# TensorE's delta stage of a hybrid encoder layer: a loop of four iterations written out, with constant waits and no increments between waits and matmuls

## The chip, the core and the metric

The kernel runs on one core of a Trainium2 chip. The metric is the device time of one execution, in microseconds. It is the median of several runs. One further execution was recorded by the hardware profiler, and all rows below come from that one.

## What is computed

One layer of a bidirectional hybrid encoder on 512 tokens of width 1024: a token mixer (8 gated DeltaNet heads beside 8 neighbourhood-attention heads) and a mixture of 32 experts. The change touches the gated delta rule alone:

```python
def gated_delta_rule_chunked(q, k, v, g, beta):      # chunks of 64 tokens, 8 chunks
    g_cum = jnp.cumsum(g, axis=-1)
    decay = jnp.where(incl, jnp.exp(jnp.where(incl, diff, 0.0)), 0.0)
    m = jnp.where(strict, jnp.einsum("bhnid,bhnjd->bhnij", k_beta, k) * decay, 0.0)
    t_inv = lax.linalg.triangular_solve(m + eye, ...)           # inverse of a 64 x 64 triangle
    u = t_inv @ (v * beta);  w = t_inv @ (k_beta * exp(g_cum))
    attn = jnp.where(incl, jnp.einsum("bhnid,bhnjd->bhnij", q, k) * decay, 0.0)
    def step(state, xs):                                         # one step per chunk
        v_new = u_c - w_c @ state
        o_c = q_c @ state + a_c @ v_new
        state = state * exp(gl_c) + k_c.T @ v_new
```

It is done once forwards and once backwards in time, and both outputs are added. The rest of the layer (projection, convolution, attention, routing, experts) stands before and behind it.

## The kernel before

The program is a row of stages. Each stage is a block in which every engine has a written program of its own, and it ends with a barrier of all engines: the projection (to about 246 us of the profiled execution), the attention (to 301), the delta stage (302.8 to 535.7), the routing, then the experts. No scheduler moves anything; the order on an engine is the order in the code, and engines meet by semaphores.

The delta stage handles the 8 chunks as 4 iterations of two chunks, one on the "even" stream and one on the "odd" stream. Partitions 0 to 63 hold the forward direction and 64 to 127 the backward one, so one set of instructions does both. Each stream has four PSUM banks. The triangular inverse is built by doubling in five joins (`JOINS`), each with an x product, a t product and a u product; the odd stream runs three steps (`SKEW`) behind the even one, so that while ScalarE and VectorE evacuate one stream's product, TensorE does the other's.

- `per_direction` (L953 to L961) is one product: 8 heads times 2 directions, 16 fp32 matmuls of 64 x 64. The profile shows each fp32 matmul as two records, so a product is 32 records. An iteration has 36 such products.
- `scores` (L974), `on_partitions` (transposes, L986), `new_values` (L1030), `outputs` (L1042) and `decays` (L967) are the other pieces.
- `steps(it, last)` (L1060) puts the pieces of an iteration in order. Near its end it already does the even stream's decays, scores and transposes of the next iteration, unless `last`.
- The loop (L1096) runs `steps` three times from one copy of the instructions, with the iteration number in a register, so the values in its waits are computed into registers. The fourth iteration is a second, straight copy with constants.
- Ahead of each product stands `pe.sem_inc(s_turnpe, 1)` (L955, L979, L1034, L1049). Nobody waits on this semaphore. It is an instruction of its own, and the waits written ahead of it are carried by it and not by the first matmul.

VectorE (L1291), ScalarE (L1178) and GpSimd (L933) have loops over the same iterations, which the change leaves alone. The stage's DMAs are two loads at its start (L892 to L896).

Of the kernel before, what the change touches and what calls it, by code (L numbers as in the profile page):

```python
# [61 lines left out]
def constants():  # L62
# [31 lines left out]
    for delta, base in ((0, 0), (-8, 16), (-16, 48)):  # L94
        col = base + q
        c0 = np.clip(col - WIN // 2, 0, GRID_W - WIN)
        k = base + delta + np.arange(WC)
        ok = (k[None, :] >= c0[:, None]) & (k[None, :] < c0[:, None] + WIN)
        masks.append(np.where(ok, 0.0, NEG))
# [745 lines left out]
def delta(k):  # L845
# [37 lines left out]
    s_tailb = k.sem("s_tailb")  # L883
    s_zeroa = k.sem("s_zeroa")
    s_turn = k.sem("s_turn")
    s_turnpe = k.sem("s_turnpe")
    ITS = STEPS // 2

    def flat(ap):
# [5 lines left out]
    with nc.Block() as block:  # L895
# [48 lines left out]
        def _(pe):  # L944
# [7 lines left out]

            def per_direction(bank, left, right):  # L953

                pe.sem_inc(s_turnpe, 1)  # L955
                for h in range(NH):
                    for d, rows in enumerate(HALVES):
                        mm = pe.matmul(bank[rows, h * CH:(h + 1) * CH], left[rows, h, :], right(rows, h, d),  # L958
                                       start=True, stop=True)
                return mm  # L960
# [7 lines left out]
            def decays(st, it):  # L968
                pe.wait_ge(st.s["g"], it + 1)
                pe.wait_ge(st.s["newout"], it + START)  # L970
                pe.matmul(st.banks[1][:, :], k.const("after"), flat(st.g), start=True,
                          stop=True).then_inc(st.s["decay"], 1)

            def scores(st, it):  # L974

                pe.wait_ge(st.s["tokens"], it * 2 + 2)
                pe.wait_ge(st.s["state"], it + START)
                pe.wait_ge(st.s["oout"], it * 2 + START)
                pe.sem_inc(s_turnpe, 1)  # L979
                for cc in range(FC):  # L980
                    for hp, d in ((0, 0), (1, 1), (0, 1), (1, 0)):
                        c = slice(d * CH, (d + 1) * CH)
                        own = HALVES[hp]
                        mm = pe.matmul(st.banks[(2, 0)[hp]][HALVES[d], cc * P:(cc + 1) * P],
                                       st.tokens[own, 1, cc, c], st.tokens[own, 0:2, cc, c], start=True, stop=True)
                mm.then_inc(st.s["score"], 1)  # L986

            def on_partitions(st, it, i):

                if i == 0:  # L990
                    pe.wait_ge(st.s["exp"], it + 1)
                if i == 2:
                    pe.wait_ge(st.s["v"], it + 1)
                for cc in range(FC):
                    mm = pe.transpose(st.banks[(1, 3, 1)[i]][:, cc * P:(cc + 1) * P],
                                      st.tokens[:, (2, 1, 0)[i], cc, :], ident)
                mm.then_inc(st.s["tok"], 1)

            def invert(st, it, n):
                s, b = st.s, st.banks  # L1000
                if n == 0:
                    pe.wait_ge(s["u0"], it * 2 + 2)
                    per_direction(b[2], st.u, unit).then_inc(s["t0"], 1)
                    return
                j = (n - 1) // 2
                if n % 2:
                    if j == 0:
                        pe.wait_ge(s["t0out"], it + 1)
                    else:
                        pe.wait_ge(s["tjoin"], it * (JOINS - 1) + j)  # L1010
                    per_direction(b[0], st.ma[:, :, 1, :], of(st.t)).then_inc(s["x"], 1)
                    return
                pe.wait_ge(s["xout"], it * JOINS + j + 1)
                if j == 0:
                    pe.wait_ge(s["qg"], it + 1)
                else:
                    pe.wait_ge(s["ujoin"], it * JOINS + j)
                if j < JOINS - 1:
                    per_direction(b[2], st.u, of(st.x)).then_inc(s["tt"], 1)
                per_direction(b[1], st.x, of(st.u)).then_inc(s["uu"], 1)  # L1020

            def weights(st, it):
                pe.wait_ge(st.s["ujoin"], it * JOINS + JOINS)
                pe.wait_ge(st.s["kg"], it * 2 + 2)
                per_direction(st.banks[0], st.kg, of(st.u)).then_inc(st.s["w"], 1)

            def queries(st):
                per_direction(st.banks[3], st.qg, unit).then_inc(st.s["q"], 1)

            def new_values(n, it):  # L1030
                st = streams[n]
                pe.wait_ge(st.s["wout"], it + 1)
                pe.wait_ge(other[n].s["state"], it + n + START)
                pe.sem_inc(s_turnpe, 1)  # L1034
                for h in range(NH):
                    for i, (left, right) in enumerate(((st.u, st.v), (st.w, st.old))):
                        for rows in HALVES:
                            mm = pe.matmul(st.banks[1][rows, h * HD:(h + 1) * HD], left[rows, h, :], right[rows, h, :],
                                           start=(i == 0), stop=(i == 1))
                mm.then_inc(st.s["new"], 1)  # L1040

            def increment(st, it):  # L1042
                pe.wait_ge(st.s["newout"], it + 1 + START)
                per_direction(st.banks[2], st.kt, of(st.new)).then_inc(st.s["ds"], 1)

            def outputs(st, it):

                pe.wait_ge(st.s["qout"], it + 1)
                pe.sem_inc(s_turnpe, 1)  # L1049
                for cc in range(FC):  # L1050
                    for i in range(2):
                        for d, hp in ((0, 0), (1, 1), (0, 1), (1, 0)):
                            h, rows = 2 * cc + hp, HALVES[d]
                            left, right = ((st.old, st.qt[rows, h, :]), (st.new, st.ma[rows, h, 0, :]))[i]
                            mm = pe.matmul(st.banks[(0, 3)[d]][HALVES[hp], cc * CH:(cc + 1) * CH], left[rows, h, :],
                                           right, start=(i == 0), stop=(i == 1))
                mm.then_inc(st.s["o"], 1)

            def steps(it, last):
                even, odd = streams  # L1060
                for n in range(INV + SKEW):
                    if n < INV:
                        invert(even, it, n)
                    if n == 0:
                        decays(odd, it)
                        scores(odd, it)
                    if n == 1:
                        for i in range(3):
                            on_partitions(odd, it, i)
                    if n >= SKEW:  # L1070
                        invert(odd, it, n - SKEW)
                    if n == INV:
                        weights(even, it)
                    if n == INV + 1:
                        queries(even)
                new_values(0, it)
                weights(odd, it)
                increment(even, it)
                queries(odd)
                outputs(even, it)  # L1080
                if not last:
                    decays(even, it + 1)
                new_values(1, it)
                if not last:
                    scores(even, it + 1)
                increment(odd, it)
                if not last:
                    for i in range(3):
                        on_partitions(even, it + 1, i)
                outputs(odd, it)  # L1090

            decays(streams[0], 0)
            scores(streams[0], 0)
            for i in range(3):
                on_partitions(streams[0], 0, i)
            with pe.Fori(0, ITS - 1) as it:  # L1096
                steps(it, last=False)
            steps(ITS - 1, last=True)

        @block.scalar  # L1100
        def _(act):
# [986 lines left out]


STAGES = [project, attend, delta, route, experts, finish]  # L2090


# [31 lines left out]
```

## Time and profile before

| | us |
|---|---|
| median of 3 runs | 1204.52 |
| lowest and highest | 1203.43, 1208.41 |
| the profiled execution, its own time | 1201.43 |
| its span, first to last instruction | 1199.5 |
| TensorE busy | 954.8 (80% of the span) |
| TensorE busy in the delta stage | 205.2 of 232.1 |

A time in the rows is counted from the start of the span. "Idle before" in brackets is how long the engine had nothing to do ahead of the group, and what ended that. "issue" means that it waited for nothing that the profile shows.

### The profile page before, as it was taken

How to read it: one execution, taken by the hardware profiler on the slowest of the kernel's cores; microseconds unless marked ns; L12 is line 12 of the kernel's file. 1: busy time of each engine (PE TensorE's matmuls, PEld its weight loads, DVE VectorE, ACT ScalarE, POOL GpSimd, SP SyncE). 2: the span in 40 equal slices, each digit the busy share in tenths (PEclk: the TensorE clock that was granted, in tenths of full speed). 3: DMA queues.
4: the chain of work that ended last, by engine and by line, in shares of the span. 5: the costliest groups of instructions: out<-in, count | busy, mean ns of one | idle time of the engine just before them, and what ended most of it. 6: DMA issues, size and time to landing. Idle time of an engine off the chain costs nothing. (4 is left out here: it accounts for less than half of the span.)

```text
span 1199.5 us, 32364 instructions
## 1 busy us (share of the span) xinstructions
PE 954.8 (80%) x13664; PEld 622.2 (52%) x13665; DVE 446.3 (37%) x841; ACT 282.4 (24%) x544; POOL 180.6 (15%) x149
## 2 busy tenths in 40 slices
PE   3699999959897978989984976799999976676640
PEld 0577776635686868875442533455555533333220
DVE  1689736886545354632464110111111110000005
ACT  3222130237321212220031221122222221111103
POOL 0433431160302040000000000000100000000015
PEclk9899999969898989999995988899999998877875
DMA  9744345100200000009035899999697999999945
GB/s 348 279 178 151 140 158 193 53 0 2 77 4 4 4 3 4 4 18 406 1 127 224 338 407 407 407 405 407 231 391 293 404 406 407 408 408 407 407 161 208
DMA packets 83649, 266.28 MB, mean 222 GB/s; under 512 B 9392, under 2 KB 9648, under 8 KB 83312
## 3 DMA queue, kind: packets, MB, share of 16 engines
q1 hardware_dynamic: 75792, 254.74, 54.7%
q0 software_dynamic: 7776, 10.30, 2.7%
q8 instruction: 70, 1.15, 0.4%
q14 instruction: 11, 0.09, 0.0%
HBM read 256.83 MB, written 8.13 MB: 221 GB/s over the span
## 5 line engine op out<-in xcount | busy, mean ns | idle before, releaser
L1867 PE MATMUL bank<-upper 128*32 128x256 f32 x1984 | 134.8, 432 | 64.3 <-DMA upper<-in_w_up 61.0
L379 PE MATMUL bank<-parts 128*128 128x512 f32 x672 | 160.2, 397 | 9.2 <-DVE parts L571 9.2
L379 PEld LDWEIGHTS bank<-parts 128*128 128x128 f32 x672 | 126.3, 190 | 42.3 <-ACT upper L474 9.4
L1867 PEld LDWEIGHTS bank<-upper 128*32 128x32 f32 x1984 | 70.3, 124 | 126.8 <-issue 88.7
L1916 POOL DMA_DIRECT2D rows<-upper x46 | 32.1, 697 | 484.4 <-DVE upper L1972 280.7
L1850 PE MATMUL bank<-upper 128*32 128x256 f32 x1504 | 101.0, 387 | 4.6 <-DVE upper L1956 4.6
L1867 PE MATMUL bank<-lower,upper 128*32 128x256 f32 x960 | 67.2, 442 | 34.1 <-DMA lower<-in_w_up 29.3
L353 POOL TENSOR_TENSOR parts<-upper,parts 128x1024 fp32r<-128x1024 f32 x28 | 70.0, 2502 | 149.4 <-DVE parts L544 149.4
L1932 ACT ACTIVATE upper<-bank 128x128 f32<-128x128 f32 x46 | 12.8, 278 | 327.4 <-PE bank L1867 327.4
L1966 DVE TENSOR_TENSOR upper<-upper,bank 128x128 f32<-128x128 f32 x46 | 13.3, 288 | 198.3 <-ACT upper L1932 198.3
L958 PE MATMUL bank<-upper 64*64 64x64 f32 x2304 | 80.8, 219 | 4.7 <-ACT upper L1139 3.1
L958 PEld LDWEIGHTS bank<-upper 64*64 64x64 f32 x2304 | 74.8, 135 | 6.3 <-issue 5.3
L958 PE MATMUL bank<-lower 64*64 64x64 f32 x2048 | 70.3, 219 | 1.6 <-issue 0.9
L1867 PEld LDWEIGHTS bank<-lower,upper 128*32 128x32 f32 x960 | 34.9, 127 | 65.6 <-issue 50.9
L1969 DVE COPY upper<-bank 128x256 f32<-128x256 f32 x46 | 19.5, 425 | 131.0 <-PE bank L1857 131.0
L958 PEld LDWEIGHTS bank<-lower 64*64 64x64 f32 x2048 | 65.6, 135 | 3.3 <-issue 3.1
L1482 PE MATMUL bank<-upper 128*128 128x512 f32 x128 | 62.4, 639 | 4.1 <-PEq L164 2.0
L1850 PEld LDWEIGHTS bank<-upper 128*32 128x32 f32 x1504 | 44.4, 111 | 35.6 <-DVE upper L1956 4.8
L1884 PE MATMUL bank<-lower,upper 128*32 128x256 f32 x928 | 62.1, 384 | 0.0
L593 DVE SCALAR_TENSOR_TENSOR upper<-upper 128x512 f32<-128x512 f32 x48 | 60.2, 1255 | 1.7
L1932 ACT ACT_TABLE_LOAD x46 | 59.0, 1283 | 0.8
L366 PE MATMUL bank<-upper 128*32 128x512 f32 x192 | 27.3, 702 | 21.3 <-DMA upper<-in_w_ada 21.3
(296 smaller groups left out, 1145.1 us busy)
## 6 DMA issues: line engine op xcount, KB each, us to landing
lower<-in_w_down SPq DMA_DIRECT2D x22, 2048.0 KB, 24.6
upper<-in_w_up SPq DMA_DIRECT2D x21, 2048.0 KB, 23.8
upper<-in_w_gate SPq DMA_DIRECT2D x21, 2048.0 KB, 23.0
upper<-in_w_ada SPq DMA_DIRECT2D x12, 2048.0 KB, 12.0
lower<-in_w_gate SPq DMA_DIRECT2D x11, 2048.0 KB, 23.0
lower<-in_w_up SPq DMA_DIRECT2D x11, 2048.0 KB, 24.4
upper<-in_w_down SPq DMA_DIRECT2D x10, 2048.0 KB, 24.1
upper<-in_w_in SPq DMA_DIRECT2D x7, 2048.0 KB, 11.8
```

Source lines behind the costliest of these rows:

```text
L353: pool.tensor_tensor(w_low[f % 4], weights_of(f), w_high[f % 4], ALU.subtract).then_inc(k.s_split, 1)
L366: mm = pe.matmul(psA[a % 2][32 * j:32 * (j + 1), :], condpad[:, c, :], w[:, c, :], start=(c < 4), stop=(c >= 4))
L379: mm = pe.matmul(out, left, right[:, c, :], start=(c == 0 and i == 0), stop=(c == KC - 1 and i == 2))
L593: ins = dve.scalar_tensor_tensor(dst, src[:, t:t + T], w, dst, ALU.mult, ALU.add)
L958: mm = pe.matmul(bank[rows, h * CH:(h + 1) * CH], left[rows, h, :], right(rows, h, d), start=True, stop=True)
L1482: mm = pe.matmul(psY[t % 2][i][:, :], mixT[:, part * FC + c, t * P:(t + 1) * P], w_out[part][:, c, i * 512:(i + 1) * 512], start=(part == ...
L1850: mm = pe.matmul(psX[strip, 0:XQ], sel[:, t, :], h2[:, t, q * XQ:(q + 1) * XQ], start=(t == 0), stop=(t == TT - 1))
L1867: mm = pe.matmul(psGU[strip, 0:2 * HQ], xT[:, c % (XQ // P), c // (XQ // P), :], gate_up[j][:, :, c, q * HQ:(q + 1) * HQ], start=(c == 0), ...
L1884: mm = pe.matmul(psY[strip, 0:XQ], heT[:, c, :], down[j][:, c, q * XQ:(q + 1) * XQ], start=(c == 0), stop=(c == DE // P - 1))
L1916: pool.dma_start(dram["rows"][bass.ds(row, SL), :].rearrange("r (h n) -> h r n", h=NQ), y[:, bass.ds(pool.snap(here, min_val=0, max_val=XQ ...
L1932: act.activation(silu, psGU[:, 0:HQ], ACT.Silu).then_inc(s_silu, 1)
L1969: dve.tensor_copy(xT.rearrange("p a b c -> p (a b c)"), psXT[:, 0:KC * SL]).then_inc(s_xTout, 1)
```

## The change

The loop of three and the last iteration become a Python loop over four iterations, so TensorE's program of the stage holds four straight copies. Each wait has a constant value. The semaphore `s_turnpe` and its five increments are gone. With two waits or more ahead of a product, the first ones stand in an instruction of their own; the last is carried by the first matmul itself. No matmul is added, taken away or moved.

```diff
@@ -883,7 +883,6 @@
-    s_turnpe = k.sem("s_turnpe")
@@ -952,7 +951,6 @@
             def per_direction(bank, left, right):
 
-                pe.sem_inc(s_turnpe, 1)
                 for h in range(NH):
@@ -976,7 +974,6 @@
                 pe.wait_ge(st.s["oout"], it * 2 + START)
-                pe.sem_inc(s_turnpe, 1)
                 for cc in range(FC):
@@ -1031,7 +1028,6 @@
                 pe.wait_ge(other[n].s["state"], it + n + START)
-                pe.sem_inc(s_turnpe, 1)
                 for h in range(NH):
@@ -1046,7 +1042,6 @@
                 pe.wait_ge(st.s["qout"], it + 1)
-                pe.sem_inc(s_turnpe, 1)
                 for cc in range(FC):
@@ -1093,9 +1088,8 @@
-            with pe.Fori(0, ITS - 1) as it:
-                steps(it, last=False)
-            steps(ITS - 1, last=True)
+            for it in range(ITS):
+                steps(it, last=it == ITS - 1)
```

The first place is TensorE at the end of an iteration. Before, the copy that the loop runs three times ends like this (an x with a number counts matmuls of the code, 16 for one product; semaphore instructions are not listed, and ISA is here a register operation):

```order
L971 MATMUL bank<-lower,upper 128x512
L1038 MATMUL bank<-upper 64x64 x32
L976 ISA
L978 REGISTER_ALU
L984 MATMUL bank<-lower 64x128 x16
L958 MATMUL bank<-upper 64x64 x16
L995 MATMUL bank<-upper,lower 128x128 x12
L1055 MATMUL bank<-upper 64x64 x32
L1096 REGISTER_ALU
L1096 COMPARE_AND_BRANCH
L958 MATMUL bank<-upper,lower 64x64 x16
L971 MATMUL bank<-upper 128x512
```

The same place now, with its line numbers (L956 is the old L958, L969 the old L971, L981 the old L984, L992 the old L995, L1034 the old L1038, L1050 the old L1055):

```order
L969 MATMUL bank<-lower,upper 128x512
L1034 MATMUL bank<-upper 64x64 x32
L981 MATMUL bank<-lower 64x128 x16
L956 MATMUL bank<-upper 64x64 x16
L992 MATMUL bank<-upper,lower 128x128 x12
L1050 MATMUL bank<-upper 64x64 x32
L956 MATMUL bank<-upper,lower 64x64 x16
L969 MATMUL bank<-upper 128x512
L981 MATMUL bank<-upper 64x128 x16
```

The matmuls follow each other as before. The branch is gone, and so are the three register operations. This place occurs three times in the new program, and after it the next iteration's own copy follows.

The second place is the middle of an iteration on TensorE, in the joins. Before:

```order
L1010 ISA
L958 MATMUL bank<-lower 64x64 x16
L958 MATMUL bank<-upper 64x64 x16
L1013 REGISTER_ALU
L958 MATMUL bank<-lower 64x64 x32
L958 MATMUL bank<-upper 64x64 x16
L1010 REGISTER_ALU
L958 MATMUL bank<-lower 64x64 x16
```

Now:

```order
L956 MATMUL bank<-upper 64x64 x16
L956 MATMUL bank<-lower 64x64 x32
L956 MATMUL bank<-upper 64x64 x16
L956 MATMUL bank<-lower 64x64 x16
L956 MATMUL bank<-upper 64x64 x32
```

Only the register operations that made the waits' values have gone; the products alternate between the streams as before.

## Rows read from the trace of the kernel before

**Rows 1.** Busy by engine over the delta stage, with PEclk, DMA share, GB/s.

```profile
302.80:534.90 232.10, 205.20 (x6006) 187.66 (x6006) 112.56 (x167) 58.16 (x98) 32.68 (x31) 0.96 0.04 13
```

**Rows 2.** TensorE's waits in this stage: total us, times, longest.

```profile
PE bank L958 <- issue: 13.9, 10, 3.7
...
PE bank L1055 <- issue: 3.1, 3, 1.1
...
PE bank L1038 <- issue: 1.3, 2, 0.7
```

**Rows 3.** TensorE's timeline, iteration 1 to 2: start, us, what, [idle before].

```profile
363.96 1.16 PE L1055 MATMUL bank<-upper 64*64 64x64 f32 x64
368.53 0.45 PE L958 MATMUL bank<-upper,lower 64*64 64x64 f32 x3 [3.41 <-issue]
371.47 1.76 PE L958 MATMUL bank<-upper,lower 64*64 64x64 f32 x29 [2.50 <-issue]
373.17 1.99 PE L971 MATMUL bank<-upper 128*128 128x512 f32 x2
375.09 1.10 PE L984 MATMUL bank<-upper 64*64 64x128 f32 x32
```

**Rows 4.** TensorE's timeline, iteration 2 to 3.

```profile
424.94 1.16 PE L1055 MATMUL bank<-upper 64*64 64x64 f32 x64
429.81 0.45 PE L958 MATMUL bank<-upper,lower 64*64 64x64 f32 x3 [3.71 <-issue]
432.73 1.77 PE L958 MATMUL bank<-upper,lower 64*64 64x64 f32 x29 [2.48 <-issue]
...
436.43 1.10 PE L984 MATMUL bank<-upper 64*64 64x128 f32 x32
```

**Rows 5.** TensorE's timeline, iteration 3 to 4.

```profile
486.44 1.16 PE L1055 MATMUL bank<-upper 64*64 64x64 f32 x64
...
488.60 1.12 PE L971 MATMUL bank<-upper 128*128 128x512 f32 x2
489.69 1.10 PE L984 MATMUL bank<-upper 64*64 64x128 f32 x32
```

**Rows 6.** The loops' branches: engine's sequencer, ns min/median/max, first and last start.

```profile
L1096 PEldq COMPARE_BRANCH  x3: 83/3470/3767, 364.8 to 487.3; - x3
...
L1291 DVEq COMPARE_BRANCH  x3: 50/56/76, 366.3 to 488.7; - x3
```

**Rows 7.** Busy by engine just after the first taken branch; PEclk before DMA share.

```profile
368.50:373.10 4.60, 2.07 (x32) 1.89 (x32) 0.00 (x0) 0.00 (x0) 0.00 (x0) 0.50 0.01 4
```

**Rows 8.** TensorE's timeline in iteration 4: the stall inside a product.

```profile
526.13 0.86 PE L958 MATMUL bank<-upper 64*64 64x64 f32 x23 [0.40 <-issue]
```

**Rows 9.** ScalarE's and TensorE's timelines: two waits, carried by a matmul and by an increment.

```profile
362.72 0.60 ACT L1131 ACTIVATE lower<-bank 128x512 f32<-128x512 f32 x1 [1.92 <-PE bank L995]
...
363.37 0.66 PE L995 MATMUL bank<-upper,lower 128*128 128x128 f32 x4 [0.25 <-ACT lower L1131]
...
403.21 0.60 ACT L1139 ACTIVATE upper<-bank 128x512 f32<-128x512 f32 x1 [3.37 <-PE bank L958]
...
403.95 1.25 PE L958 MATMUL bank<-upper 64*64 64x64 f32 x28 [0.79 <-ACT upper L1139]
```

**Rows 10.** TensorE's timeline in iteration 4, stretches in which it doesn't idle.

```profile
509.22 2.07 PE L958 MATMUL bank<-lower 64*64 64x64 f32 x64
...
515.83 1.13 PE L958 MATMUL bank<-upper 64*64 64x64 f32 x32
...
523.42 2.08 PE L1038 MATMUL bank<-lower 64*64 64x64 f32 x64
525.29 0.45 PE L958 MATMUL bank<-upper 64*64 64x64 f32 x8
```

**Rows 11.** TensorE's timeline in iteration 1, the first join.

```profile
320.65 1.15 PE L958 MATMUL bank<-lower 64*64 64x64 f32 x32 [0.38 <-DVE lower L1239]
```

**Rows 12.** DMA queues over the stage: packets, MB, share of 16 engines.

```profile
q8 instruction: 52, 0.85, 1.5%
```

## The prediction

> **What bounds the kernel now.** I read the profile in this order. The page's chain of waits covers only the last 33 us, so it says nothing about this stage; the stages have to be taken one by one. In the delta stage the DMA engines are busy 0.04 of the time at 13 GB/s [rows 1], most of it the two loads at its start. So no transfer runs under this stage that would end at its old time if the stage got shorter. Over the stage TensorE is busy 205.20 of 232.10 us, VectorE 112.56, ScalarE 58.16, GpSimd 32.68 [rows 1]. TensorE bounds it, and what it loses is 232.1 - 205.2 = 26.9 us. The stage ends in a barrier, and the engines start the next stage together, so a microsecond off TensorE's program is a microsecond off the kernel as long as the others keep up.
>
> The list of TensorE's waits [rows 2] names the losses: 13.9 + 3.1 + 1.3 = 18.3 us of "issue", which means no engine was being waited for. The timeline shows where. At the end of iterations 1 and 2 TensorE stops for 3.41 us, does three records, and stops again for 2.50 us [rows 3]; the second time it is 3.71 and 2.48 us [rows 4]. Into iteration 4 there is no stop [rows 5]. That is the only one of the three transitions at which the loop's branch is not taken, and the branch's own record says the same: 83 ns once, 3.47 and 3.77 us otherwise [rows 6].
>
> **The taken branches.** The whole transition is measured from the start of the last L1055 group to the start of L984 of the next iteration, over the same matmuls each time:
> - 1 to 2: 375.09 - 363.96 = 11.13 us [rows 3].
> - 2 to 3: 436.43 - 424.94 = 11.49 us [rows 4].
> - 3 to 4: 489.69 - 486.44 = 3.25 us [rows 5].
>
> So the branches cost 7.88 + 8.24 = 16.12 us. That is 4 us more than the four stops (3.41 + 2.50 + 3.71 + 2.48 = 12.10 us). The rest is the clock: after the stop the granted clock is 0.50 of full, the lower level of 1.2 GHz [rows 7], and the decay matmul L971 takes 1.99 us [rows 3] where it takes 1.12 after the untaken branch [rows 5]. With four straight copies all three transitions have the form of [rows 5]. I take the full 16.12 us. Entering the loop costs nothing now (no stop is charged to it), so nothing is gained there.
>
> The Trainium skill, "Advanced Engine Details and Errata", section Control Flow Timing, puts a compare-and-branch at about 108 ns. By that figure the two branches would be worth some 0.2 us. The trace shows it for the untaken branch (83 ns) and VectorE's taken ones [rows 6], and not for TensorE's two taken ones. "Runtime: NRT & Kernel Launch", section Instruction fetch mechanics, has the rule for those: a taken branch whose target is no longer held must fetch it first. The trace agrees: the small loops of VectorE return in 50 to 76 ns.
>
> **Who keeps up at the transitions.** VectorE's branch takes at most 76 ns [rows 6], and the transition 3 to 4, where all engines run without a stop, shows TensorE waiting for nobody [rows 5]. One thing differs there: GpSimd is done by then, while at 1 to 2 and 2 to 3 it works beside VectorE. The nearest row for that is iteration 1, where TensorE then waited 0.38 us for VectorE's first join [rows 11]. The stops hid it in iterations 2 and 3. I charge 2 x 0.38 = 0.76 us. Its bounds are 0 and 1.5 us (twice as long).
>
> **The increments and what carries the waits.** Before, a wait is carried by the increment; now by the matmul. Both forms can be seen [rows 9]. The matmul's: ScalarE ends at 362.72 + 0.60 = 363.32, TensorE starts at 363.37, 0.05 us later. The increment's: 403.21 + 0.60 = 403.81, start at 403.95, 0.14 us later. That gives 0.09 us for each wait that really ends late; I count two in each iteration, 8 x 0.09 = 0.7 us. Where nothing is waited for, the seven products from 509.22 to 515.83, each with its increment, take 0.944 us each; the 64 records of L1038, with nothing between them, take 525.29 - 523.42 = 1.87 us, 0.935 for 32 [rows 10]. That leaves 0.01 us for the increment. The stage has 82 instructions that only handle semaphores where 194 ran before, so 112 less make 1.1 us. The bounds of both together are 0 and 4.5 us (0.04 us for each of 112); below nothing I see no reason, as an instruction fewer in front of the same matmul adds no work. I take 1.8 us. The register operations go as well. Iteration 4 has none, and no stop in the loop's iterations stands at one; they are in the same bounds.
>
> **The stalls inside products.** Of the 18.3 us of issue, 12.10 belong to the branches and 6.2 us are left. They stop TensorE in the middle of a product, where no wait stands. The last iteration has only one of 0.40 us [rows 8]. Instructions arrive in 52 transfers in the stage [rows 12], 232.1 / 52 = one each 4.5 us, and I read the stalls as late instructions. They stay or shift as the code's boundaries fall elsewhere. The bounds: all gone as in iteration 4, which leaves 4 x 0.4 = 1.6 us and gains 4.6 us; or half as much again, which loses 3.1 us. I take nothing, because the stall at L1055 comes three times [rows 2], once in each of iterations 1 to 3, and iteration 1 has no taken branch ahead of it.
>
> **Sum.** 16.12 - 0.76 + 1.8 + 0 = 17.2 us. The profiled execution's span of 1199.5 becomes 1182.3 us, its own time of 1201.43 becomes 1184.2. It lies 3.1 us under the median, so the median of 1204.52 becomes 1187.3. The bounds are 16.12 - 1.5 + 0 - 3.1 = 11.5 and 16.12 - 0 + 4.5 + 4.6 = 25.2 us.
>
> **Rivals.**
> 1. *Only part arrives, because another limit steps in at the transitions*: VectorE and GpSimd need the time of the stop, or the next copy's first instructions arrive late although nothing jumps. Against it stands [rows 5]; for it, that iteration 3 to 4 lacks GpSimd and that the straight stalls reach 1.1 us [rows 2]. If each of the two transitions keeps 3 to 4 us, the gain is 17.2 - 7 = 10 us: 1194.5 us.
> 2. *The issue stalls were the loop's doing too* and vanish with it: 17.2 + 4.6 = 21.8 us, and 24.5 with the upper bound of the increments: 1180.0 to 1182.7 us.
> 3. *Slower: straight code is delivered too slowly.* The mechanism: each of the 52 deliveries in the stage ends in a stall like the worst at L1055, 1.1 us [rows 2]. That costs 57 us less the 6.2 already there, so 51 - 17 = 34 us net, 1238.5 us. It turns into a loss once the average stall of a delivery exceeds today's by 17.2 / 52 = 0.33 us. Against it: the loop body does not stay loaded even now. Deliveries run on at one per 4.5 us in the loop, and in iteration 4, all straight, they stall once.
> 4. *No difference*: the branch's time is in truth a wait for something else which then shows, or the later stages give the time back. The barrier and the quiet DMA queues [rows 1] speak against the second, the 83 ns record against the first. Without the 16.12 us the gain is 1.8 - 0.76 = 1 us: 1203.5 us. The figure of "Advanced Engine Details and Errata" in the Trainium skill, cited above, points to this case.
>
> **Chances.** The forecast (gain 13 to 20 us) 0.66. Rival 1 (gain 6 to 13) 0.13. Rival 2 (over 20) 0.13. Rival 3 0.03. Rival 4 with a gain under 6 us 0.05. A difference of 0.5% or 6 us is about what a measurement of this kernel can tell from none: faster 0.92, same 0.05, slower 0.03. The range leaves out the extremes of rivals 1 and 2 and all of 3 and 4: 1181.5 to 1194.5 us.
>
> **What would show it.** Right: in the new trace every transition between iterations, from the last L1050 group to L981, takes about 3.3 to 3.6 us, with no stop over 0.5 us and a granted clock of 1.0; the stage is 215 us long and all behind it is as it was. Waits that end late start their matmul 0.05 us after ScalarE's end. The issue stalls inside products still sum to some 6 us. Wrong: a stop of microseconds at a transition without a branch (rival 1), an issue sum near 1.6 us (rival 2) or far above 6 (rival 3), or a shorter stage with a longer one behind it (rival 4).

## The result and the profile after

The changed kernel takes 1172.54 us (median of 4 runs, 1170.26 to 1173.74) against 1203.97 us before in the same comparison: ratio 0.973, 95% interval 0.9701 to 0.976. It is 31 us faster. The forecast was 1187.3 us, with 1181.5 as the lower end. The sign was right, the size was not: the gain is nearly twice the one forecast.

The span went from 1199.5 to 1171.1 us. Over the delta stage, from its first matmul to the next stage's first one, it went from 536.93 - 302.81 = 234.12 to 508.95 - 304.53 = 204.42 us. So 29.7 us came out of the stage; the rest of the span grew by 1.3 us, as two executions differ. This stretch, "the stage" below, is what all experiments are compared by.

Busy time by engine over the stage, in the changed kernel (the columns of [rows 1]):

```profile
304.50:506.90 202.40, 194.81 (x6006) 181.13 (x6006) 111.63 (x167) 58.19 (x98) 32.37 (x31) 0.98 0.05 15
```

TensorE now idles 7.6 us instead of 26.9, so 19.3 of the 29.7 us were idle time. The other 10.4 were busy time: the same 6006 records take 194.81 us where they took 205.20 [rows 1]. Some 4.2 of these lie at the two taken branches, where the granted clock had fallen to 0.50, the level of 1.2 GHz [rows 7]: those transitions were busy 5.22 and 5.30 us and are now busy 3.14 each. The other 6 us or so are delay that didn't show as idle. A record of a 64 x 64 matmul lasts some 0.22 us, and in the mean a record starts every 0.03 us, so a delay shorter than a record is covered by the record before and counts as busy.

TensorE's waits in the stage, the changed kernel, which answer to [rows 2]:

```profile
PE bank L949 <- issue: 3.1, 1, 3.1
PE bank L956 <- ACT upper L1133: 2.8, 4, 0.7
```

Apart from the stage's first matmul (3.1 us, as before), "issue" is gone: the 12.1 us at the branches and also the 6.2 us inside products, iteration 4's 0.40 [rows 8] among them. The transition from iteration 1 to 2, TensorE's timeline, which answers to [rows 3]:

```profile
362.08 1.16 PE L1050 MATMUL bank<-upper 64*64 64x64 f32 x64
363.06 1.10 PE L956 MATMUL bank<-upper,lower 64*64 64x64 f32 x32
364.09 1.13 PE L969 MATMUL bank<-upper 128*128 128x512 f32 x2
365.31 1.10 PE L981 MATMUL bank<-upper 64*64 64x128 f32 x32
```

365.31 - 362.08 = 3.23 us where it was 11.13; the other two take 3.22 and 3.12 us where they took 11.49 and 3.25. The transitions gave 25.87 - 9.57 = 16.30 us, as forecast (16.12). The other 13.4 us came from between the transitions. There the forecast had 1.8 - 0.76 = 1.0 us.

### The profile page after: what moved, and what is told of

Its sections match the earlier page's. It is cut to its first block and busy times, and to the rows that moved or that the text cites. A ratio compares the mean times of both kernels' runs of the same rounds, so it can differ in the third digit from the quotient of the medians.

```text
span 1171.1 us, 32200 instructions
## 1 busy us (share of the span) xinstructions
PE 951.3 (81%) x13664; PEld 620.9 (53%) x13665; DVE 442.3 (38%) x841; ACT 282.1 (24%) x544; POOL 179.7 (15%) x149
## 5 line engine op out<-in xcount | busy, mean ns | idle before, releaser
L956 PE MATMUL bank<-upper 64*64 64x64 f32 x2304 | 76.9, 219 | 3.5 <-ACT upper L1133 2.8
L956 PEld LDWEIGHTS bank<-upper 64*64 64x64 f32 x2304 | 71.8, 135 | 4.4 <-ACT upper L1133 3.3
L956 PE MATMUL bank<-lower 64*64 64x64 f32 x2048 | 68.4, 219 | 0.4 <-DVE lower L1233 0.3
L956 PEld LDWEIGHTS bank<-lower 64*64 64x64 f32 x2048 | 63.9, 135 | 1.9 <-DVE lower L1233 0.9
L366 PE MATMUL bank<-upper 128*32 128x512 f32 x192 | 29.9, 761 | 19.8 <-DMA upper<-in_w_ada 19.8
```

Source lines behind the costliest of these rows:

```text
L366: mm = pe.matmul(psA[a % 2][32 * j:32 * (j + 1), :], condpad[:, c, :], w[:, c, :], start=(c < 4), stop=(c >= 4))
```

## The experiments

One correction first. Of several waits ahead of a product it is the first written that the product itself carries (its first weight load, in the trace), and the later ones stand in an instruction of their own; the text on the change and one expectation below say it the other way round. So the changed kernel still has 73 semaphore instructions that wait, beside 152 weight loads that carry a wait; with all increments kept they are 145 and 24. "Carried by the first matmul" below means this.

Each kernel has one profiled execution, and each stage length below is one reading; where a median is given, it is of 4 runs against the kernel before.

### One taken branch instead of two

```diff
-            with pe.Fori(0, ITS - 1) as it:
+            steps(0, last=False)
+            with pe.Fori(1, ITS - 1) as it:
                 steps(it, last=False)
```

> All increments kept; iteration 0 is a straight copy, iterations 1 and 2 share the loop, iteration 3 is a straight copy. One branch is taken instead of two. If a taken branch costs 8.1 us each: 1203.97 - 8.1 = 1195.9 us, and one transition of about 11.3 us is left in the trace. If the cost belonged to the loop as a whole (its register waits): no difference, or nearly the whole 16 us.

1189.40 us, ratio 0.9898 (0.9874 to 0.9921), 6.5 us below the time expected; the stage 221.64 us, 12.5 less than before. The one transition left with a taken branch:

```profile
415.10 1.16 PE L1055 MATMUL bank<-upper 64*64 64x64 f32 x64
419.90 0.68 PE L958 MATMUL bank<-upper,lower 64*64 64x64 f32 x16 [3.64 <-issue]
422.96 1.12 PE L958 MATMUL bank<-upper,lower 64*64 64x64 f32 x16 [2.37 <-issue]
...
426.01 1.90 PE L984 MATMUL bank<-upper 64*64 64x128 f32 x32
```

10.91 us, against 3.26 us at the straight one: 7.65 us for a branch, near the 7.88 and 8.24 of before. The second stop comes after 16 records, not 3. The loop's first instruction now lies elsewhere in the code, and the second stop moved with it. All three transitions together take 17.4 us where they took 25.87. The other 4.0 us of the 12.5 are not a transition; this already says that something else moves with the code.

The DMA records show what the branch waits for. Instructions arrive in transfers of 16 KB, and each has a start and an end in the trace. This is the kernel before from 364 to 373 us, over the first taken branch, in 40 slices of 0.225 us:

```profile
GB/s 0 0 0 0 0 0 0 73 0 0 0 0 0 0 0 0 0 0 0 0 0 73 0 0 0 0 0 0 0 0 0 0 0 0 0 0 0 0 0 0
```

The branch's record begins at 364.79. A transfer starts at 365.73 and ends at 366.75; the record ends at 368.26, and TensorE restarts at 368.53 [rows 3]. The next transfer runs from 368.91 to 369.99, and the second stop ends at 371.47. At the second taken branch, and at the one taken here, it is the same: a transfer 1.0 to 1.2 us after the branch begins, the record's end 1.3 to 1.4 us after the transfer's, then another transfer and the end of the second stop 1.3 to 1.4 us after it. So both stops wait for code.

### All increments kept, four straight copies

The changed kernel with every `pe.sem_inc(s_turnpe, 1)` put back.

> Four straight copies, every increment kept as it was. Theory A (the taken branches cost 16.3 us, the increments and what carries the waits cost the other 13 us, stalls inside products among it): about 1203.97 - 16.3 = 1187.7 us, stalls inside products still summing to some 6 us in the delta stage. Theory B (those stalls belong to the loop, the increments are nearly free): the stalls are gone and the time is 1175 to 1181 us.

1182.16 us, ratio 0.9836 (0.981 to 0.9861), between the two theories. The stage is 214.52 us: 19.6 less than before, 10.1 more than the changed kernel. The transitions take 3.34, 3.34 and 3.24 us. So, with the code where it lies here, the loop was worth 19.6 us: 15.94 at its two taken branches and 3.7 elsewhere. The increments and what carries the waits are worth 10.1 us, again with the code at this place. The waits (TensorE, this kernel) and one of the places:

```profile
PE bank L1055 <- issue: 2.3, 3, 1.1
...
PE bank L958 <- issue: 1.1, 3, 0.5
...
PE bank L1038 <- issue: 0.6, 1, 0.6
```

```profile
354.89 0.69 PE L1055 MATMUL bank<-lower 64*64 64x64 f32 x32
356.60 0.69 PE L1055 MATMUL bank<-lower 64*64 64x64 f32 x29 [1.02 <-issue]
```

The stalls inside products are still there, 4.1 us in seven places, in code without a branch or a register. Before they were 6.2 us, so 2.1 of the loop's 3.7 us elsewhere are stalls.

### Increments ahead of the waits

The same number of increments, but each before its product's waits, so that a matmul carries a wait again:

```diff
             def new_values(n, it):
                 st = streams[n]
+                pe.sem_inc(s_turnpe, 1)
                 pe.wait_ge(st.s["wout"], it + 1)
                 pe.wait_ge(other[n].s["state"], it + n + START)
-                pe.sem_inc(s_turnpe, 1)
```

> Four straight copies with the same number of increments, but each stands ahead of the waits, so that the last wait is carried by the first matmul of the product as in the changed kernel. Theory A1 (what costs is that an instruction of its own carries the wait, so TensorE's program can't run ahead): as the changed kernel, 1172.5 to 1175 us, no stalls inside products. Theory A2 (what costs is the increment itself, wherever it stands): as with all increments kept, about 1187 us.

1175.19 us, ratio 0.978 (0.9749 to 0.9812), the stage 205.97 us, no stall inside a product. This program has more instructions that only handle semaphores in the stage than the one with the increments behind the waits (251 against 195), and it is 8.5 us shorter in the stage. That speaks against the increment itself as the cost.

### Only the increments that carry no wait taken out

```diff
-            def per_direction(bank, left, right):
+            def per_direction(bank, left, right, bare=False):
...
-                pe.sem_inc(s_turnpe, 1)
+                if not bare:
+                    pe.sem_inc(s_turnpe, 1)
```

> Four straight copies; of the 40 increments of an iteration only the 10 that carry no wait are removed (the u products of the first four joins of both streams, and the queries). Theory A1 (the wait's carrier costs): no gain, within 1 us of all increments kept, about 1187. Theory A2 (each increment costs the same): a quarter of the 13 us, about 1184.

1177.70 us, ratio 0.9798 (0.9767 to 0.983), the stage 211.49 us, stalls 1.3 us in two places. Both times expected were missed (1187 and 1184). The gain of 3.0 us in the stage over all increments kept is near a quarter of the 10.1 us (2.5), as A2 has it, and not the nothing of A1, and 2.8 of it are stalls that went. By itself this contradicts the run before it. What both runs also change is where each instruction lies.

### Waits in an instruction of their own, without increments

In the kernel with the increments ahead of the waits, each increment becomes a wait that is always met. It stands first, so the matmul carries it, and the real waits stand apart:

```diff
-                pe.sem_inc(s_turnpe, 1)
+                pe.wait_ge(s_esums, 3)
```

> Four straight copies without any increment, but each product's waits stand in a semaphore instruction of their own; its first matmul carries a wait that is always met. Theory A1 (the separate instruction as carrier of a late wait costs, the increment doesn't): the delta stage, from its first matmul to the first one behind it, is about as long as with all increments kept, 214.5 us, with stalls inside products of 1 to 4 us in it; time 1180 to 1183 us. Theory A3 (only a wait together with an increment costs): as the changed kernel, 204.4 us, no stalls, 1172.5 us.

1177.82 us, ratio 0.9781 (0.9765 to 0.9798), the stage 211.72 us. Without one increment in its products it is 7.3 us longer than the changed kernel, which A3 excludes; A1's 214.5 us and 1180 to 1183 us are missed by 2 to 3 us. This speaks for the instruction that carries a wait as the cost; the place of the code differs here too, which the last group of runs takes up. Of the 4.7 us of "issue" in it, four times 0.73 are waits for ScalarE, and 1.8 us are stalls. The restart after such a wait, here and in the changed kernel (ScalarE's row, then TensorE's):

```profile
343.61 0.60 ACT L1142 ACTIVATE upper<-bank 128x512 f32<-128x512 f32 x1 [3.39 <-PE bank L957]
...
344.31 0.88 PE L957 MATMUL bank<-upper 64*64 64x64 f32 x23 [0.73 <-issue]
```

```profile
392.27 0.60 ACT L1133 ACTIVATE upper<-bank 128x512 f32<-128x512 f32 x1 [3.14 <-PE bank L956]
...
392.92 0.80 PE L956 MATMUL bank<-upper 64*64 64x64 f32 x20 [0.70 <-ACT upper L1133]
```

0.10 us after ScalarE's end with the wait apart, 0.05 us with the matmul carrying it, 0.14 with an increment [rows 9].

### Two short loops in the changed kernel

```diff
             for it in range(ITS):
                 steps(it, last=it == ITS - 1)
+                if it < 2:
+                    with pe.Fori(0, 2):
+                        pe.sem_inc(s_turnpe, 1)
```

> The changed kernel with a loop of two turns around one increment at the end of iterations 0 and 1: two taken branches, as before, but to a target three instructions back. Theory J (a taken branch costs where its target is thousands of instructions back): transitions of 3.3 to 3.6 us, time 1172.5 to 1173.5 us. Rival (TensorE pays 8 us for any taken branch in this stage): transitions of about 11 us, 1188 us.

1172.08 us, ratio 0.973 (0.9711 to 0.975): no difference from the changed kernel in the median. The stage of the profiled execution is 206.33 us, 1.9 longer, of which 1.3 lie in the two transitions with a loop and 0.25 are one stall. The branches' record, and the first transition:

```profile
L1095 PEldq COMPARE_BRANCH  x4: 76/144/232, 363.2 to 413.4; - x4
```

```profile
362.13 1.16 PE L1051 MATMUL bank<-upper 64*64 64x64 f32 x64
363.88 1.15 PE L957 MATMUL bank<-upper,lower 64*64 64x64 f32 x32 [0.59 <-issue]
...
366.01 1.10 PE L982 MATMUL bank<-upper 64*64 64x128 f32 x32
```

A taken branch to a target three instructions back has a record of at most 232 ns and makes the transition 3.88 us instead of 3.23, a little more than theory J expected. No transfer of instructions falls between this branch and the restart. So 8 us is the price of the far target, a loop body of more than 3,000 instructions, and not of the branch.

### The code shifted: where the stalls lie

The next four runs put further increments at the stage's start, which do nothing but move all later code:

```diff
+            for _ in range(128):      # 256, 64 and 192 in others
+                pe.sem_inc(s_turnpe, 1)
             for st in streams:
                 for name in ("decay", "score", "tok", "new", "o"):
```

> Four straight copies with all increments, and 128 further increments at the stage's start, which shift all later code by half a block of 16 KB (these 128 take about 6.5 us by themselves). If the stalls inside products are late instruction blocks, they fall at other matmuls than with all increments kept (there at the first L1055 group of iterations 1 to 3), and their sum changes from 4.1 us. If they come from a wait that the profile doesn't show, they stay at the same matmuls.

> The changed kernel with 128 increments at the stage's start. Theory A1 (its program runs ahead, so that a block is asked for early enough wherever the boundary falls): no stalls inside products, iterations of 49.0 us as in the changed kernel. Rival (the changed kernel's stalls are gone because its boundaries happen to lie well): stalls appear, iterations of 50 us or more.

> Four straight copies with all increments and 256 further ones at the stage's start: the code behind them is shifted by exactly one block of 256 instructions, so the block boundaries fall as with all increments kept, but TensorE's code has some 39 us to arrive ahead of the stage (128 took 19.4 us, 153 ns each). If where the boundaries fall decides: stalls of some 4 us at the first L1055 group again, iterations of 51.3 to 52.3 us, the first matmul to the next stage 214.5 us. If the head start decides: no stalls and iterations of 49.7 us, as with 128.

> As before with 64 further increments, a quarter of a block. If where the boundaries fall decides, the sum of stalls differs from both 0 (half a block) and 4.1 us (none), most likely between them, and every stall lies where the instruction count is 14 modulo 64 short of the old boundary (a count of 141 or so modulo 256 after the padding is counted in). Iterations of 50 to 52 us.

Their whole times (1195.38, 1192.73, 1223.70 and 1191.12 us) contain the further increments, so only the stage counts. All increments kept: with 128 the seven stalls are gone, and the stage is 208.13 us, 6.4 less. With 256 they are back (4.4 us in nine places, stage 214.74, within 0.2 us of the one without further increments; this is the only pair with the code at the same place). With 64 there are five, 2.1 us, stage 212.38. The changed kernel with 128 has no stall, and its stage is 205.35 us. One L1057 group (the old L1055), with 256 and then with 128:

```profile
393.51 0.69 PE L1057 MATMUL bank<-lower 64*64 64x64 f32 x32
395.22 0.69 PE L1057 MATMUL bank<-lower 64*64 64x64 f32 x29 [1.02 <-issue]
```

```profile
373.46 1.13 PE L1057 MATMUL bank<-lower 64*64 64x64 f32 x62
```

A head start of some 39 us (256 increments) didn't help; half a block's shift did. So where the code lies decides.

The place can be counted. I numbered TensorE's instructions in the built program, four for a matmul of the code (two weight loads, two matmuls) and one for any other, found the number at each stall and took it modulo 256:

```
all increments kept      141 142 141 142 138 141 139
the same, shifted by 256 141 141 142 141 140 142 138 141 139
the same, shifted by 64  140 139 140 139 140
kernel before, iter. 1   140 143 143
waits apart (stalls)     142 142 139
```

Every stall inside a product stands at the same place modulo 256, over 138 to 143, within the few records by which such a count is uncertain. So do the stalls of all later runs below. 256 instructions are one transfer: the 52 of [rows 12] carry 0.85 MB, 16 KB each, or 64 bytes an instruction. The place is passed some 12 times in each iteration and stalls only sometimes.

The transfers' own records show that the stalls are late code, as the prediction read them. There is one transfer for each pass of the place (47 for 48 passes with all increments kept, 46 for 47 in the changed kernel), and it lasts 0.9 to 1.5 us. All 41 listed stalls inside products of the straight kernels, here and below, end 1.2 to 1.6 us after a transfer has ended. The one at 356.60 above, for instance: the transfer ended at 355.06. With all increments kept, 16 of 47 transfers end less than 1.6 us ahead of the matmul at the place; in the changed kernel 2 of 46 do. They also start later there: 1.06 us after the matmul at the place in the mean, against 0.57 us in the changed kernel.

That is also the Trainium skill's account, "Runtime: NRT & Kernel Launch", section Instruction fetch mechanics: instructions come in 16 KiB blocks of 256 while the previous ones run. It calls the cost of a boundary mostly hidden. The trace agrees on the block, and puts up to 1.1 us on boundaries that aren't hidden.

### Who carries the waits, over several places

> The changed kernel with 64 increments at the stage's start. If its program is free of stalls wherever the boundaries fall: none here, iterations of 49.0 to 49.3 us. If it was luck: stalls appear at 64, with iterations of 50 us or more.

> The changed kernel with 192 increments at the stage's start, the fourth place of the boundaries. As with 64: none if it doesn't depend on the place, iterations of 49.0 to 49.3 us; otherwise stalls and 50 us or more.

The changed kernel had one stall at a quarter and none at three quarters:

```profile
512.76 1.15 PE L1037 MATMUL bank<-upper 64*64 64x64 f32 x32 [0.72 <-issue]
```

Last, the increments ahead of the waits and the waits apart were moved too, with 64 and 128 increments at the stage's start.

> Straight copies, each increment ahead of its product's waits, 64 increments at the stage's start. C (a late wait carried by an instruction of its own costs): no stalls or under 0.8 us here as in the changed kernel, stage 205 to 207 us. I (the increment's own 153 ns costs): stalls of 2 us and a stage of 212 us, as with the increments behind the waits at a quarter.

> The same with 128. C: stage 205 to 207 us. I: as with the increments behind the waits, 208 to 214.5 us depending on the place.

> Straight copies without increments in the products, each product's waits in an instruction of their own, 64 increments at the stage's start. C: stage 208 to 214 us, varying with the place, as with increments. I: stage 204.5 to 206 us.

> The same as the waits apart at a quarter, with 128 increments at the stage's start. C: 208 to 214 us. I: 204.5 to 206 us.

The stage in us (first matmul to the next stage's first), by the number of increments at its start:

| late waits carried by | increments in the products | 0 | 64 | 128 | 192 | mean |
|---|---|---|---|---|---|---|
| the increment (all kept) | yes | 214.5 | 212.4 | 208.1 | | 211.7 |
| an instruction of their own | no | 211.7 | 210.4 | 210.2 | | 210.8 |
| the first matmul | yes, ahead | 206.0 | 207.6 | 207.2 | | 206.9 |
| the first matmul (changed) | no | 204.4 | 206.0 | 205.4 | 204.9 | 205.2 |

C is the nearer theory: who carries the wait is worth 211.7 - 206.9 = 4.8 us with increments and 210.8 - 205.2 = 5.6 us without, in the mean of the places measured. The spread is wide: with increments it is 8.5 us at 0 and 0.9 us at 128, without them 7.3 and 4.8 us. C's 205 to 207 us with the increments ahead were missed by 0.6 and 0.2 us. I's forecasts (2 us of stalls and 212 us with increments ahead at a quarter, 204.5 to 206 us with the waits apart) failed by far more. The increments themselves come out at 0.9 and 1.7 us, which is little for single readings at three or four places. The lower rows have at most 0.7 us of stalls.

Where the carrier's price lies can be read from the starts of the 6006 records, which are the same matmuls in all straight kernels. Each record's distance from the one before, less the same distance in the changed kernel (the median of its four places), sums to this, in us, at 0, 64 and 128:

| late waits carried by | within some records of the place modulo 256 | in the first four records of a product |
|---|---|---|
| the increment (all kept) | 7.1, 5.5, 0.7 | 2.4, 2.1, 2.8 |
| an instruction of their own | 4.1, 4.1, 4.2 | 2.2, 1.2, 1.3 |
| the first matmul, increments ahead | 1.3, 1.2, 2.2 | 0.0, 0.9, 0.0 |

All other places together sum to less than 0.5 us. So the price has two parts. One is late code, most of it stalls and delays too short to be listed. The other, 1 to 3 us, lies at the starts of products and is there even where no code comes late (all kept, 128).

## Why the prediction was wrong in its size

Step by step, as it put them:

- **What bounds, and whether a gain arrives**: right that TensorE bounds the stage and that a gain arrives. The stage lost 29.7 us and the kernel 31, with an interval that includes 29.7. Rival 4 (nothing arrives) is out. Wrong is "what it loses is 26.9 us": that counts only idle time and takes the 205.2 us of busy time as work. Busy time fell by 10.4 us, some 6 of them outside the transitions.
- **The taken branches, 16.12 us**: right, 16.30 measured. That the target's distance makes the price was argued there; the short loops and the transfers at the two stops show it. The 108 ns that the Trainium skill ("Advanced Engine Details and Errata", section Control Flow Timing) gives for a compare-and-branch fits the near target (76 to 232 ns) and not the far one (3.47 us for the record alone [rows 6], 8 us in all).
- **Who keeps up, -0.76 us**: not seen. The changed kernel waits for VectorE's first join once, 0.29 us in iteration 1, and in iterations 2 and 3 not at all. Small.
- **The stalls inside products, 0**: this step failed. It saw late code and still valued it at nothing, because iteration 1 had stalls without a taken branch ahead of it. That proves only that the branch isn't their cause. They hang on two things that the change does alter: what carries the waits, and where each boundary falls. All 6.2 us went, which the step had as an upper bound of 4.6.
- **The increments and what carries the waits, 1.8 us**: this step failed more. It priced an increment at 0.01 us from a stretch of iteration 4 [rows 10] where the code was on time, and bounded both edits by 4.5 us. Together with the stalls, taking the increments out of straight code gave 10.1 us. By the means of the table, 6.5 us of them are the carrier and the increments over all places. The other 3.6 us are luck of place: all increments kept lies 2.8 us above its mean at 0, and the changed kernel 0.8 us below its own.
- **The range**: rival 2 (stalls gone too) had the right direction and 21.8 us. The sum's bounds ended at 25.2 us. The stalls were priced by the list of idle times, which leaves the short delays out: a shift by 128 took 4.1 us of listed stalls out and shortened the stage by 6.4. And the increments were priced where nothing came late, as a matter apart from the stalls, while taking them out lessened both.

Why the carrier matters is shown in its place and not in its mechanism. The Trainium skill, "Perfetto Trace Analysis", section Per-engine timelines, has one. A semaphore instruction waits in the sequencer, which reads nothing further until the wait is met; a matmul is pushed into a wait queue, and the sequencer goes on. The trace agrees at the starts of products: restarts after 0.05 us instead of 0.10 to 0.14, and 1 to 3 us more there in the kernels whose waits stand apart. For the late code the same mechanism would mean that TensorE's program is further ahead and the next transfer starts earlier. At 0 that is so (0.74 us after the place with increments ahead, 0.92 with the waits apart), but at 64 and 128 the transfers start no earlier with increments ahead (0.95 and 0.88 us) than with the waits apart (0.85 and 0.83), and the stage is still 2.8 and 3.0 us shorter. So why the carrier changes what late code costs is open.

Open is also how the loop's 3.7 us outside the transitions, 2.1 of them stalls, divide into register operations, the new places of the code after a jump, and luck of place. A loop without increments wasn't tried.

## What to carry to other kernels

In a TensorE program of thousands of small matmuls, look for idle time that no engine ends ("issue"), and count its place in instructions: if it recurs modulo 256, suspect late code, and look at the instruction transfers beside it. Let a matmul carry the late wait (4.8 to 5.6 us here), and don't return over a loop body of thousands of instructions (8 us each time here). Don't take busy time for work: 10.4 of the 29.7 us gained here had counted as busy. Compare such variants at several shifts of the code before believing a difference of a few microseconds: here the same program moved by 128 instructions had a stage 6.4 us shorter.

## What was not expected of the hardware

An increment costs TensorE's sequencer three times what its record says. The 128 at the stage's start of the shifted changed kernel:

```profile
L946 PEldq EVENT_SEMAPHORE  x128: 51/51/51, 300.9 to 320.3; - x128
```

The record is 51 ns, but the starts run from 300.9 to 320.3 us: 19.4 / 127 = 0.153 us each. Forty of them in an iteration are 6 us of the sequencer's time by this estimate. Almost all of that is hidden: with the increments ahead of the waits the stage has 168 more of them than the changed kernel, an estimated 25.7 us, and is 1.7 us longer.
